# Feed-forward evacuation: one VectorE reduction over both halves of a bank pair in place of a ScalarE copy and a VectorE add

**Profiler page.** How to read it: one execution, slowest core, us unless ns; L and a number is a source line. 1 busy time by engine, 2 the same in 40 slices (tenths; PEclk the granted TensorE clock), 3 DMA queues, 4 the chain that set the end, 5 groups by cost and what they waited for, 6 DMA issues and landing times.

```text
span 1938.3 us, 26383 instructions
## 1 busy us (share of the span) xinstructions
PE 1925.9 (99%) x9974; PEld 1632.5 (84%) x9974; DVE 1381.2 (71%) x1666; ACT 1038.7 (54%) x1195; POOL 181.6 (9%) x161
## 2 busy tenths in 40 slices
PE   9999999999999999999999999999999999999998
PEld 8888878888888888788888878888888878888887
DVE  7666777766776667767667666577888666677887
ACT  6444665544454455655444654456556554456664
POOL 1000230000000004103002101040001301000000
PEclk9999999999999999999999999999999999999999
DMA  8555545555455545446555544564554554555553
GB/s 329 191 185 184 203 145 185 186 184 190 174 197 192 195 153 212 160 171 233 195 189 179 177 171 152 209 241 175 193 195 154 185 182 157 212 199 193 194 192 111
DMA packets 53592, 364.69 MB, mean 188 GB/s; under 512 B 6160, under 2 KB 7440, under 8 KB 10512
## 3 DMA queue, kind: packets, MB, share of 16 engines
q1 hardware_dynamic: 49392, 349.53, 50.2%
q0 software_dynamic: 1616, 10.49, 1.5%
q10 hardware_dynamic: 2512, 3.67, 0.6%
HBM read 360.52 MB, written 1.05 MB: 187 GB/s over the span
## 4 chain that ended last, share of the span: by engine, by line
PE 97%; DVE 1%; issue 1%; ACT 1%; DMA 0%; POOL 0%; POOLq 0%; SPq 0%; DVEq 0%
PE up_two L1795 13%; PE gate_two L1795 13%; PE up_two L1800 7%; PE gate_two L1800 7%; PE gate_two L1726 6%; PE gate_two L1728 6%; PE gate_two L1727 6%; PE low_two L1726 5%; PE low_two L1727 5%; PE low_two L1728 5%; PE bank L1726 5%; PE bank L1728 5%; PE bank L1727 5%; PE low_two L1795 1%; PE bank L1981 1%; PE up_two L2020 1%
## 5 line engine op out<-in xcount | busy, mean ns | idle before, releaser
L1046 DVE TENSOR_TENSOR w_lo<-raw,w_hi 128x2048 fp32r<-128x2048 f32 x315 | 726.9, 2308 | 208.3 <-ACT w_hi L600 202.6
L600 ACT ACTIVATE w_hi<-raw 128x2048 fp32r<-128x2048 f32 x319 | 609.1, 1910 | 96.9 <-PE low_two L1728 34.6
L1795 PE MATMUL up_two<-br_parts,w_hi 128*128 128x512 f32 x1152 | 276.6, 391 | 0.0
L1795 PE MATMUL gate_two<-br_parts,w_hi 128*128 128x512 f32 x1120 | 274.0, 390 | 1.4 <-DVE w_lo L1233 1.2
L1795 PEld LDWEIGHTS gate_two<-br_parts,w_hi 128*128 128x128 f32 x1120 | 209.4, 188 | 45.7 <-issue 2.5
L1795 PEld LDWEIGHTS up_two<-br_parts,w_hi 128*128 128x128 f32 x1152 | 211.9, 188 | 41.4
L1726 PE MATMUL gate_two<-w_lo,br_parts 128*128 128x512 f32 x480 | 192.2, 400 | 0.0
L1728 PE MATMUL gate_two<-w_hi,br_parts 128*128 128x512 f32 x480 | 187.3, 390 | 0.0
L1727 PE MATMUL gate_two<-w_hi,br_parts 128*128 128x512 f32 x480 | 187.0, 390 | 0.0
L1800 PE MATMUL gate_two<-br_parts,w_lo 128*128 128x256 f32 x1120 | 155.2, 283 | 0.0
L1800 PEld LDWEIGHTS up_two<-br_parts,w_lo 128*128 128x128 f32 x1152 | 148.7, 191 | 5.5
(11 more groups left out here) (316 smaller groups left out, 3005.5 us busy)
## 6 DMA issues: line engine op xcount, KB each, us to landing
raw<-stream SPq DMA_DIRECT2D x328, 1024.0 KB, 4.8
area<-rows POOLq DMA_DIRECT2D x4, 1024.0 KB, 5.2
area<-rpb POOLq DMA_DIRECT2D x2, 1536.0 KB, 8.4
raw<-stream SPq DMA_DIRECT2D x8, 256.0 KB, 7.4
area<-rows POOLq DMA_DIRECT2D x2, 768.0 KB, 4.8
konst<-consts SPq DMA_DIRECT2D x1, 1472.0 KB, 9.5
area<-xT ACTq DMA_DIRECT2D x4, 256.0 KB, 6.9
x<-x_rows SPq DMA_DIRECT2D x1, 1024.0 KB, 12.7
```

The source lines that it names most:

```text
L600: act.activation(w_hi[:, s, :], raw[:, s, :], ACT.Copy).then_inc(hi_ready[s], 1)
L1046: dve.tensor_tensor(w_lo[:, s, :], raw[:, s, :], w_hi[:, s, :].bitcast(F32), ALU.subtract).then_inc(lo_ready[s], 1)
L1795: pe.matmul(pair[:, f, :, :], w_hi[:, s, at:at + P], parts[:, :, k, :], start=k == 0, stop=False, skip_group_check=True)
```

**Timings so far.**

| | before |
|---|---|
| time, median of 3 runs | 1938.93 us |
| profiled execution, span | 1938.3 us |
| TensorE (PE) busy | 1925.9 us, 99% |
| VectorE (DVE) busy | 1381.2 us, 71% |
| ScalarE (ACT) busy | 1038.7 us, 54% |
| VectorE busy, 20 to 190 us (a first-network feed-forward) | 116.1 of 170 us |
| VectorE busy, 1720 to 1900 us (the last feed-forward in the main) | 144.5 of 180 us |
| ScalarE busy, 1720 to 1900 us | 112.3 of 180 us |
| granted TensorE clock, mean | 0.999 of full speed |

**Computes.**

```python
def swiglu(h, w_gate_up, w_down):                      # first network, twice per layer
    a, b = jnp.split(h @ w_gate_up, 2, axis=-1)        # D_FF = 2816 columns each
    return (jax.nn.silu(a) * b) @ w_down

def conv_glu_ffn(x, w_up, conv_w, conv_b, w_down):     # second network, once per layer
    h = x @ w_up
    hp = jnp.pad(h, ((0, 0), (1, 1), (0, 0)))
    h = hp[:, :-2] * conv_w[0] + hp[:, 1:-1] * conv_w[1] + hp[:, 2:] * conv_w[2] + conv_b
    a, b = jnp.split(h, 2, axis=-1)
    return (jax.nn.gelu(a) * b) @ w_down
```

**Modification.** In all feed-forwards of both networks VectorE reduces over the half index of the bank pair, from the banks straight into the SBUF tile. ScalarE's copy and its signal are gone, and with them VectorE's wait for the copy. VectorE waits instead for the previous pair's product, which read the tile that is now overwritten (in the second network for `ple_mul` at the first up chunk).

```diff
+            def both_halves(out, pair):
+                return dve.tensor_reduce(out, pair.rearrange("p f h t -> p f t h"), mybir.AxisListType.X, ALU.add)
...
 # ScalarE, first network's step
                     if kind == "A":
-                        lower_half(glu_a, gate_two).then_inc(gate_part.sem, 1)
                         split_after(here, c, turn)
                         if c != c0:
                             gated(i)
-                    if kind == "B":
-                        lower_half(glu_b, up_two).then_inc(up_part.sem, 1)
...
 # ScalarE, second network's step
                     if kind == "A":
-                        lower_half(up_gate, gate_two).then_inc(gate_part.sem, 1)
                         split_after(here, c, turn)
...
                     if kind == "B":
-                        if c == MIX2 + 1:
-                            act.wait_ge(ple_mul.sem, here.at(ple_mul, 4))
-                        lower_half(up_other, up_two).then_inc(up_part.sem, 1)
...
 # VectorE, first network's step
                     if kind == "A":
-                        dve.wait_ge(gate_part.sem, here.at(gate_part, i + (f * PAIRS + 1)))
-                        add_upper(glu_a, gate_two).then_inc(gate_sum.sem, 1)
+                        if c != c0:
+                            dve.wait_ge(prod_ready.sem, here.at(prod_ready, i + f * PAIRS))
+                        both_halves(glu_a, gate_two).then_inc(gate_sum.sem, 1)
...
 # VectorE, second network's step
                     if kind == "A":
-                        dve.wait_ge(gate_part.sem, here.at(gate_part, i + 1))
-                        add_upper(up_gate, gate_two).then_inc(gate_sum.sem, 1)
+                        if c != MIX2:
+                            dve.wait_ge(prod_ready.sem, here.at(prod_ready, i))
+                        both_halves(up_gate, gate_two).then_inc(gate_sum.sem, 1)
                         split_after(here, c, turn)
...
                     if kind == "B":
-                        dve.wait_ge(up_part.sem, here.at(up_part, i + 1))
-                        add_upper(up_other, up_two).then_inc(up_sum.sem, 1)
+                        if c == MIX2 + 1:
+                            dve.wait_ge(ple_mul.sem, here.at(ple_mul, 4))
+                        else:
+                            dve.wait_ge(prod_ready.sem, here.at(prod_ready, i))
+                        both_halves(up_other, up_two).then_inc(up_sum.sem, 1)
```

More of the change, by code:

```diff
@@ L305, in hybrid_and_neighbourhood_kernel @@
         rstd_ready = signal("rstd_ready", 3)
-        gate_part = signal("gate_part", 2 * PAIRS, PAIRS)
         gate_sum = signal("gate_sum", 2 * PAIRS, PAIRS)
-        up_part = signal("up_part", 2 * PAIRS, PAIRS)
         up_sum = signal("up_sum", 2 * PAIRS, PAIRS)
@@ L1144, in step @@
                     if kind == "B":
-                        dve.wait_ge(up_part.sem, here.at(up_part, i + (f * PAIRS + 1)))
-                        add_upper(glu_b, up_two).then_inc(up_sum.sem, 1)
+                        if c != c0 + 1:
+                            dve.wait_ge(prod_ready.sem, here.at(prod_ready, i + f * PAIRS))
+                        both_halves(glu_b, up_two).then_inc(up_sum.sem, 1)
                         if c != c0 + 1:
```

**Predicted.** TensorE, busy 99% of the span, was taken to bound the kernel before; VectorE's longer chain would make each of the second network's two layers end 5 to 6 us later, 11 us in all: 1950 us, range 1943 to 1960.

**After the run.** The edit cost 0.64% of the run time.

The changed kernel takes 1952.01 us (median of 5 runs, 1950.73 to 1952.57) against 1939.21 us before (1938.92 to 1940.22 beside it): a ratio of 1.0064, 95% interval 1.0054 to 1.0075. It is 0.6% slower. The profiled execution after took 1950.73 us with a span of 1948.9 us, 10.6 us over the span before. The two traces show less than the medians do: the one after is the fastest of the five, 1.3 us under their median, and the span before of 1938.3 us is that of a slower execution than most (two others of the kernel before with that span took 1940.09 and 1940.15 us).

What follows compares the result with a forecast made beforehand.

Steps and rivals of the forecast that it cites:

- The cost of the reduction: Each gate or up evacuation: VectorE reduction over 1,024 elements per partition estimated at 1.23 us, replacing a 0.69 us add.
- The turn of VectorE: Second network's loop: VectorE's chain grows from 16.35 us to 17.2, up to 17.4 us, against TensorE's 16.57 us.
- The lag out of the loop: Second network's loop: VectorE falls behind 0.6 to 0.8 us per turn, six turns losing about 4.2 us.
- The four evacuations after the loop: Second network, four dense evacuations behind the loop: some 1.3 us more lag (2.1 less 0.8 idle).
- The loss per layer: Second network: each of the two layers ends 5 to 6 us later, with little slack at the end.
- The first network: First network's feed-forwards: VectorE has about 30% to spare, so no effect expected.
- The total: Whole kernel: 11 us later in all, 1950 us, range 1943 to 1960; chance of slower by over 0.2% 0.80.

**Why the prediction was right.**

**The main cause.** In the second network's feed-forward loop VectorE had 16.57 us per turn, TensorE's time, and its own chain already filled it but for 0.20 us. The reduction takes 1.22 us where the add took 0.69 us, twice per turn; the turn became 17.26 us in the last layer and 17.16 us in the one before. Over the loop's turns and the four evacuations behind it VectorE fell behind until its last hidden tile came 4.6 us late in the first of these two layers and 5.2 us late in the second. TensorE, never kept waiting there before, waited for the tenth gate sum and for that tile. One unused operation of about the missing length behind each of VectorE's adds, put into the kernel before with no reduction in it, gave 1951.6 us against 1952.0 us with the change; the changed kernel with 1.36 us per turn of other VectorE work left out gave 1940.3 us.

Step by step:

- *The cost of the reduction.* It was put at 1.23 us from two other operations' time per element; the trace has 1.221 to 1.223 us. Right.
- *The turn of VectorE.* It was put at 17.2 to 17.4 us, falling behind by 0.6 to 0.8 us per turn; measured 17.26 and 17.16 us, and 0.69 and 0.59 us. Right in size, with two small errors that nearly cancel. The 16.35 us that the estimate starts from is the turn that leaves the loop; the full turns before took 16.57 us. The turn that leaves the loop took 17.03 us after, not 17.2 us, as freeing ScalarE gave back more than the 0.20 us that was taken off.
- *The lag out of the loop.* About 4.2 us was forecast. In the last layer, set against the layer's own start (5.59 us late), the tenth pair's gate evacuation starts 3.9 us late (1908.81 against 1899.36); in the layer before it is 3.2 us. A little less than forecast.
- *The four evacuations after the loop.* They were to add some 1.3 us. In the last layer the last hidden tile comes 5.2 us late (1931.48 against 1920.67), so 1.4 us more; 1.35 us in the layer before. Right.
- *The loss per layer.* Forecast 5 to 6 us, measured 5.0 and 5.1 us against the trace before. The last layer's 5.1 us is VectorE's chain, as forecast. In the layer before, that chain accounts for 4.3 us, less than forecast; a further 1.7 us came from a low TensorE clock behind the last wait, which the forecast did not have, and 1 us of this is hidden because the trace before had a low clock of its own in that layer. That the layer's number still falls near the range is in part luck. *Where* the loss shows was told incompletely: the prediction named only the last weight part and hidden tile, but TensorE first stopped for a gate sum (1.4 and 2.0 us). In the last layer the wait at the end was shorter for it, since VectorE's chain sets the end either way.
- *The first network.* The forecast was that nothing would happen. VectorE's slack is real: with the reduction in the first network alone the kernel took 1939.65 us against 1939.29 us. But this step missed a small term: the first gate bank of all is evacuated while VectorE is still busy with the first weights, and TensorE waits 0.9 us for it; the second network then begins 0.58 us late. Of this some 0.3 us may be the spread between executions: the trace with the reduction for gate banks of the second network only, whose first network is that of before, has the same mark 0.27 us late.
- *The total.* 1950 us was predicted, 11 us over before; the median is 1952.01 us, 12.8 us over. The two traces account for 10.6 us. The trace after is 1.3 us under its median, and the trace before belongs to an execution some 0.9 us over its own, for which its low clock in the second network's first layer (about 1 us) would be enough. Why executions of one kernel differ by 1 to 2 us stays open.

The share of busy time would have misled here. The Trainium skill, page "Perfetto Trace Analysis", section "Identifying the Most-Contended Engine", takes the engine with the highest occupancy as the most contended, and judges TensorE's own headroom by its use of the peak rate and the busy share of its weight loads. By the shares that is TensorE (matmuls 99%, weight loads 84%), and it did bound the kernel before; VectorE was 71% busy overall and 80% in the last feed-forward. The trace of the kernel before shows what VectorE's share leaves out, in the last loop turn:

```profile
1894.28 0.69 DVE L1061 TENSOR_TENSOR hid_lo<-area,hid_hi 128x512 fp32r<-128x512 f32 x1 [0.84 <-ACT hid_hi L655]
1896.02 2.29 DVE L1046 TENSOR_TENSOR w_lo<-raw,w_hi 128x2048 fp32r<-128x2048 f32 x1 [1.04 <-ACT w_hi L600]
```

In a turn of 16.57 us VectorE stood still for 0.84 and 1.04 us while ScalarE rounded the hidden tile and the next weights. These waits lie inside VectorE's own chain, as ScalarE starts on the hidden tile only when VectorE's product is done, and on the next weights only after that tile; with the program's order as it is they are no slack. Whether another order would fill them was not tried. Counted with them, the chain was 99% full.

**What to carry to other kernels.**

Here, moving work from one helper engine to another beside a main engine that is 99% busy was free only up to a threshold. To find it, add up the helper's chain through one loop turn, with the waits inside it that no faster neighbour shortens, and compare it with the main engine's turn. Take a full turn and not the one that leaves the loop: they differed by 0.2 us here. Over the threshold the excess is multiplied by the number of turns and paid once the buffers' slack is used up, at the end of the loop, far from where it arises. The reduction over two halves was paid per element read: one 1.22 us operation replaced 1.29 us of two engines working side by side, and the sum of work fell while the chain of the fuller engine grew.

**What the runs showed of the hardware.**

TensorE's granted clock fell after the longer of the new waits. It stood still for 2.0 us before 1910.17 us; the sixteen matmuls that followed took 5.50 us where they take 3.82 us elsewhere. In the layer before, it stood still for 2.6 us before 1482.79 us. The views of two stretches after these waits (us, then each engine's busy time, granted clock, DMA):

```profile
core 0: us, PE busy (x) PEld busy (x) DVE busy (x) ACT busy (x) POOL busy (x), PEclk, DMA share, GB/s
1483.00:1488.00 5.00, 5.00 (x16) 3.93 (x16) 4.90 (x7) 0.36 (x1) 0.00 (x0) 0.66 0.75 238
...
1910.00:1915.00 5.00, 4.83 (x14) 3.88 (x15) 4.96 (x8) 2.90 (x3) 0.00 (x0) 0.66 0.68 251
```

A mean of 0.66 is a mixture of the two levels, 2.4 and 1.2 GHz. The same happened twice in the kernel with the unused VectorE operations: behind waits of 2.0 and 2.3 us the sixteen matmuls took 5.50 and 5.40 us.

```profile
1460.59 5.50 PE L1801 MATMUL gate_two<-br_parts,w_hi 128*128 128x512 f32 x16 [2.01 <-DVE area L1104]
```

Behind the waits of 0.9 to 1.4 us in these two kernels the clock stayed at its upper level; behind the one of 1.4 us the sixteen matmuls took 3.90 us.

In the last layer this cost nothing more, as VectorE's chain set the end and the next wait was shorter for it (1.0 us, against 2.6 us in the layer before). In the layer before, the low clock came right after the last wait, where no later wait took it up, and cost 1.7 us: the same matmuls ran 4.89 us late before it (1477.90 against 1482.79 us) and 6.58 us late after it (1483.34 against 1489.92 us).

The kernel before had a low clock of its own a little later (0.72 of full speed from 1491 to 1497 us), which the changed kernel did not have, so that about 1 us came back: the delay was still 6.58 us at 1491.68 against 1498.26 us, and 5.59 us at 1498.99 against 1504.58 us. This low stretch did not follow one of the long waits, as the kernel before has none. In three other kernels TensorE met no wait over 1.2 us in that layer either: two of them (the reduction in the first network only, and for gate banks only) kept the upper level in that stretch, and the changed kernel without the residual base dipped as the kernel before did. What sets it off stays open. In order, the kernel before, then the reduction in the first network only, then without the residual base:

```profile
1491.00:1497.00 6.00, 5.32 (x32) 5.35 (x33) 5.03 (x13) 5.80 (x13) 0.56 (x1) 0.72 0.01 3
1491.00:1497.00 6.00, 5.11 (x41) 4.73 (x40) 4.92 (x13) 5.24 (x13) 0.00 (x0) 1.00 0.01 3
1491.00:1497.00 6.00, 5.26 (x32) 5.05 (x31) 4.91 (x13) 5.23 (x13) 0.00 (x0) 0.72 0.01 3
```
